# Decode rows' keys and values in column groups, and scores ahead of the projection unit

### Which function is being tuned?

```python
h = rmsnorm(x, norm_mix_pre)
z = h @ w_in                                  # D_MODEL 1024, every block 512 columns wide
rq, rk, rv, rg, dq, dk, dv = jnp.split(z, cuts, axis=-1)
...
rk = rope(rk.reshape(B, L, RET_HEADS, RET_DK), pos) * (RET_DK ** -0.5)
dk = rope(dk.reshape(B, L, 2 * DIFF_HEADS, DIFF_DK), pos)
...
p = jax.nn.softmax(s, axis=-1).reshape(B, DIFF_HEADS, 2, Lq, Lk)
a = p[:, :, 0] - lam * p[:, :, 1]
o = jnp.einsum('bhqk,bkhv->bqhv', a.astype(v.dtype), v)
...
mix = jnp.concatenate([ret_out, diff_out], axis=-1) @ w_out
x = x + rmsnorm(mix, norm_mix_post)
u = rmsnorm(x, norm_ffn_pre) @ w_up
f = jnp.square(jax.nn.relu(u)) @ w_down
```

### What does the change do?

The decode tile is no longer a visit of the schedule, so its four projection units (DKB, DVB, RK, RV) are gone, and with them four slots of the loop. In their place `project_dec` multiplies the 32 decode rows, with the norm's gain applied to the rows, by the raw weights, before VectorE overwrites them with the low part; each of the four heads' 128 columns goes to its own group of 32 columns of the array. The results lie packed (128 rows of 128) and are rotated, scaled, turned and unpacked by DMA from there. In TensorE's program the scores of a slot now stand ahead of the slot's projection unit. The slot orders of `maxima` on VectorE and `probs` on ScalarE are as before. The last unit of attention now ends with the loop, and the output projection takes its input blocks in another order, with the last turned piece between its parts.

```diff
-        self.visit_tile = [DEC_TILE, *own, *prev, *own, DEC_TILE, *prev, *own]
+        self.visit_tile = [*own, *prev, *own, *prev, *own]
...
+    DKB_DEC, DVB_DEC, RK_DEC, RV_DEC, RK_TURN = 6, 6, SECOND - 1, SECOND + 2, SECOND + 2
+    MIX = NU - 4
+    dec_at = {4: (DVB, (0, 1)), 5: (DVB, (2, 3)), SECOND - 3: (RK, (0, 1)), SECOND - 2: (RK, (2, 3)),
+              SECOND: (RV, (0, 1)), SECOND + 1: (RV, (2, 3))}
...
+            def project_dec(b, pieces):
+
+                u, i = DEC_UNITS.index(b), SLOT[b]
+                pe.wait_ge(s_dg, 1)
+                if b == RK:
+                    pe.wait_ge(d_exp, DB)
+                elif b == RV:
+                    pe.wait_ge(s_dk, RK_TERMS)
+                for h in pieces:
+                    pe.wait_ge(s_w[i][h], 16 * LOAD[b])
+                    for k in range(h * KT // PIECES, (h + 1) * KT // PIECES):
+                        for j in range(HEADS):
+                            last = nc.tensor.matmul(DZ[u][j * DEC:(j + 1) * DEC], xg[:, k, :], w_raw[i][:, k * N + j * HD:k * N + (j + 1) * HD],
+                                                    start=(k == 0), stop=(k == KT - 1))
+                    last.then_inc(s_dz, 1)
...
             pe.wait_ge(s_set, 2)
-            for s in range(END):
+            project_dec(DKB, range(PIECES))
+            for s in range(NU):
                 a = s - ATT
                 if (wb := att_block(a, TURN)) is not None:
                     turn_probs(*wb)
+                if (wb := att_block(a, 0)) is not None:
+                    scores(*wb)
                 if s == INTER:
                     for i in range(OWN_TILES):
                         ret_inter(i)
-                if s < NU:
-                    project(s)
+                project(s)
...
-                if (wb := att_block(a, 0)) is not None:
-                    scores(*wb)
                 if (wb := att_block(a, TURN)) is not None:
                     times_v(*wb)
...
+                if s in dec_at:
+                    project_dec(*dec_at[s])
...
-        for d in range(4):
-            for k in range(HEADS):
-                out_step(d, k)
-        for d in range(4):
-            for k in range(HEADS, KT):
-                out_step(d, k)
+        for part in (range(0, 3), range(3, 6), range(6, KT)):
+            for d in range(4):
+                for n in part:
+                    out_step(d, n)
+            if part[0] == 0:
+                self.last_turned(pe)
```

More of the change, by code:

```diff
@@ L64, in __init__ @@
         prev = list(range(PREV_TILES))
-        self.visit_tile = [DEC_TILE, *own, *prev, *own, DEC_TILE, *prev, *own]
+        self.visit_tile = [*own, *prev, *own, *prev, *own]
         self.visits = len(self.visit_tile)
-        first, again, last = 3, TILES + 3, self.visits - 2
-        self.own_visits = {DQ: (1, 2), RQ: (1, 2), RG: (last, last + 1)}
+        first, again, last = 3, DEC_TILE, self.visits - 2
+        self.own_visits = {DQ: (0, 1), RQ: (0, 1), RG: (last, last + 1)}
         self.proj = []
@@ L79, in __init__ @@
         tiles(DVB, (0, 1, 2))
-        tiles(DKB, (first,))
-        tiles(DVB, (first,))
         heads(RQ)
-        for v in range(first + 1, first + PREV_TILES - 3):
+        for v in range(first, again - 3):
             tiles(DKB, (v,))
             tiles(DVB, (v,))
-        tiles(DKB, range(first + PREV_TILES - 3, first + PREV_TILES))
-        tiles(DVB, range(first + PREV_TILES - 3, first + PREV_TILES))
+        tiles(DKB, range(again - 3, again))
+        tiles(DVB, range(again - 3, again))
         self.second = len(self.proj)
-        tiles(RK, range(TILES, TILES + 3))
-        tiles(RV, range(TILES, TILES + 3))
-        for v in range(again, again + PREV_TILES - 3):
+        tiles(RK, range(again, again + 3))
+        tiles(RV, range(again, again + 3))
+        for v in range(again + 3, last - 3):
             tiles(RK, (v,))
             tiles(RV, (v,))
-        tiles(RK, range(again + PREV_TILES - 3, again + PREV_TILES))
-        tiles(RV, range(again + PREV_TILES - 3, again + PREV_TILES))
+        tiles(RK, range(last - 3, last))
+        tiles(RV, range(last - 3, last))
         heads(RG)
@@ L121, in __init__ @@
         for v in range(self.visits):
-            self.buf[v] = v % 3 if v <= first else (v - first - 1) % 3
+            self.buf[v] = v if v < first else (v - 1) % 3
             earlier = [u for u in range(v) if self.buf[u] == self.buf[v]]
@@ L132, in __init__ @@
             self.round_at.setdefault(min(max(at + 2, start - 2), start - 1), []).append(v)
-        for v in range(first, TILES):
-            self.mean_at[self.first_of_visit[v] - 1] = v
-        self.mean_at[2], self.mean_at[3] = 1, 2
+        self.mean_tile = [*own, 0, DEC_TILE, *prev[1:]]
+        for v in range(first, again):
+            self.mean_at[self.first_of_visit[v] - 1] = v + 1
+        self.mean_at[2], self.mean_at[3], self.mean_at[5] = 1, 2, DEC_MEAN
         assert [v for s in sorted(self.round_at) for v in self.round_at[s]] == list(range(first, self.visits))
@@ L533, in spread_factors, with step, out_step @@
             last.then_inc(self.s_norm, 1)
-        def step(out, b, i, k, rows_from):
+        def step(out, b, i, k, rows_from, first, end):
             s, c = SLOT[b], k * N + i * P
-            pe.wait_ge(self.s_lo, rows_from + k + 1)
-            if k % (KT // PIECES) == 0:
-                pe.wait_ge(s_wlo, PIECES * b + 1 + k // (KT // PIECES))
+            pe.wait_ge(self.s_lo, rows_from + 1)
+            pe.wait_ge(s_wlo, PIECES * b + 1 + k // (KT // PIECES))
             for q, (w, r) in enumerate(three(w_hi[s][:, c:c + P], w_lo[s][:, c:c + P], self.rh[:, k, :], self.rl[:, k, :])):
-                last = nc.tensor.matmul(out[:, 0:COLS], w, r, start=(k == 0 and q == 0), stop=(k == KT - 1 and q == 2))
+                last = nc.tensor.matmul(out[:, 0:COLS], w, r, start=(first and q == 0), stop=(end and q == 2))
             return last
-        def out_step(d, k):
-            if k == 0:
+        def out_step(d, n):
+            if n == 0:
                 if d < KT - 1:
@@ L550, in out_step @@
                     pe.wait_ge(self.s_yc, 1)
-            last = step(self.bank[self.OUT_BANK[d]], W_OUT + d // 4, d % 4, k, 0)
-            if k == KT - 1:
+            last = step(self.bank[self.OUT_BANK[d]], W_OUT + d // 4, d % 4, self.ORDER[n], n, n == 0, n == KT - 1)
+            if n == KT - 1:
                 last.then_inc(self.s_o, 1)
-        for d in range(4):
-            for k in range(HEADS):
-                out_step(d, k)
-        for d in range(4):
-            for k in range(HEADS, KT):
-                out_step(d, k)
+        for part in (range(0, 3), range(3, 6), range(6, KT)):
[4 more added lines that the diff above has]
+                self.last_turned(pe)
         for d in range(4, KT):
-            for k in range(KT):
-                out_step(d, k)
+            for n in range(KT):
+                out_step(d, n)
         column_sums(0)
@@ L578, in tensor @@
             else:
[L579 removed]
+                pe.wait_ge(self.s_yc, KT)
             for k in range(KT):
[L581 removed]
+                last = step(self.up_bank(f), W_UP + f // 4, f % 4, k, KT + k, k == 0, k == KT - 1)
             last.then_inc(self.s_u, 1)
@@ L704, in mixing @@
     apart = place.at
+    xg = Place(nc, g["mix_at"] - 4 * KT * DEC)("dec_rows", [P, KT, DEC])
     first = Place(nc, apart)
+    packed_early = first.at + 3 * 4 * HEADS * N
     kc = [first(f"cache_kT{i}", [P, HEADS, N]) for i in range(2)]
@@ L712, in mixing @@
     qrope = first("q_rope", [P, 2, 2, COLS])
-    assert first.at <= g["mix_at"], (first.at, g["mix_at"])
+    dec_rope = [first("dec_k_rope", [P, 96]), Place(nc, (first.at + 511) // 512 * 512)("dec_ret_rope", [P, 192])]
+    assert first.at <= g["mix_at"] - 4 * KT * DEC, (first.at, g["mix_at"])
     third = Place(nc, g["third_at"])
     qRs, qup = third("ret_q_sin", [P, HEADS, COLS]), third("ret_q_decay", [P, HEADS, COLS])
-    ob = Place(nc, g["third_at"] + 8 * SEQ)("dec_o_blocks", [P, DB, HD])
-    p = [Place(nc, g["third_at"] + 8 * SEQ * i)(f"probs{i}", [P, 2, SEQ]) for i in range(2)]
+    ob = third("dec_o_blocks", [P, DB, HD])
+    p = [Place(nc, g["third_at"] + 8 * SEQ * (1 - i))(f"probs{i}", [P, 2, SEQ]) for i in range(2)]
     second = Place(nc, apart)
@@ L732, in mixing @@
     sfin = Place(nc, second.at + 8 * N)("final_state", [P, N])
+    packed_at = second.at + 4 * N
     ra01, ra11, ra00 = (second(f"ret_scoresT{n}", [P, N]) for n in ("01", "11", "00"))
@@ L737, in mixing @@
     assert second.at <= g["mix_at"], (second.at, g["mix_at"])
+    packed = [[Place(nc, at)(f"dec_packed{i}", [P, 5, HD])[:, n, :] for n in range(5)] for i, at in enumerate((packed_early, packed_at))]
     upper = g["mix_at"] + 4 * HEADS * COLS
@@ L760, in mixing @@
     s_hi, s_lo = sem("rows_hi"), sem("rows_lo")
```

(121 more changed lines are left out.)

157 lines of the change are left out of this document (96 added, 61 removed).

### What does the profiler show before the change?

One profiled execution on the slowest core, in us unless ns is written; L12 is line 12 of the kernel. 1 busy time (PEld: TensorE's weight loads), 2 busy tenths in 40 slices (PEclk: granted clock), 3 DMA queues, 4 the chain that ended last, 5 costly groups with the idle time before them and its releaser, 6 DMA issues.

```text
span 818.4 us, 15224 instructions; the slowest of 8 cores (812.6 to 818.4 us)
## 1 busy us (share of the span) xinstructions
PE 774.5 (95%) x4969; PEld 661.3 (81%) x4969; DVE 400.7 (49%) x680; ACT 340.6 (42%) x708; POOL 188.0 (23%) x203
## 2 busy tenths in 40 slices
PE   4999999999998899999999999999889899999994
PEld 2878777777786567788787777789889899999994
DVE  4665242222235746543455543646546778754422
ACT  5552333333425433423433443425554645544420
POOL 0312140101120241312332241432423332210000
PEclk9999999999999999999999999999989999999998
DMA  8977998876548431132212112046463365456501
GB/s 244 298 228 219 291 283 252 231 223 201 149 120 225 141 94 51 44 91 64 71 58 83 57 44 90 11 156 206 157 219 104 105 206 161 160 197 202 182 30 52
DMA packets 55049, 122.74 MB, mean 150 GB/s; under 512 B 7520, under 2 KB 27872, under 8 KB 52800
## 3 DMA queue, kind: packets, MB, share of 16 engines
q1 hardware_dynamic: 54976, 121.78, 47.8%
HBM read 109.54 MB, written 11.16 MB: 147 GB/s over the span
## 4 chain that ended last, share of the span: by engine, by line
PE 76%; ACT 6%; DVE 6%; issue 5%; DMA 3%; POOL 2%; DVEq 0%; SPq 0%; ACTq 0%; POOLq 0%
PE bank L1684 38%; PE bank L542 13%; PE bank L598 11%; PE bank L1762 3%; PE bank L1740 3%; ACT probs L1223 3%; PE bank L1751 2%; ACT rows_hi L1170 1%; DMA k_scratch<-kT_out 1%; DVE w_lo L317 1%; DVE small_values L1451 1%; PE bank L1787 1%; DMA x<-xt 1%; PE bank L1811 1%; ACT v L1185 1%
## 5 line engine op out<-in xcount | busy, mean ns | idle before, releaser
L1684 PE MATMUL bank<-w_hi,rows_hi 128*128 128x512 f32 (+1 forms) x544 | 220.8, 406 | 12.5 <-DVE w_lo L317 12.5
L1684 PE MATMUL bank<-w_lo,rows_hi 128*128 128x512 f32 (+1 forms) x544 | 214.6, 394 | 0.0
L1684 PE MATMUL bank<-w_hi,rows_lo 128*128 128x512 f32 (+1 forms) x544 | 214.4, 394 | 0.0
L1684 PEld LDWEIGHTS bank<-w_hi,rows_hi 128*128 128x128 f32 (+1 forms) x544 | 100.7, 185 | 44.0 <-issue 22.0
L1684 PEld LDWEIGHTS bank<-w_hi,rows_lo 128*128 128x128 f32 (+1 forms) x544 | 100.8, 185 | 25.8 <-issue 0.8
L1684 PEld LDWEIGHTS bank<-w_lo,rows_hi 128*128 128x128 f32 (+1 forms) x544 | 101.1, 186 | 22.4 <-issue 0.5
L1380 DVE TENSOR_TENSOR rows_lo<-x,rows_hi 128x1024 fp32r<-128x1024 f32 (+2 forms) x36 | 43.0, 1197 | 154.8 <-ACT rows_hi L1170 154.7
L1083 POOL TENSOR_TENSOR rotated<-cos_term,sin_term 128x512 f32<-128x512 f32 (+1 forms) x34 | 45.6, 1340 | 276.4 <-DVE sin_term L1401 276.3
L317 DVE SCALAR_TENSOR_TENSOR w_lo<-w_raw,gains,w_hi 128x512 fp32r<-128x512 f32 x120 | 87.7, 798 | 34.9 <-ACT w_hi L305 34.5
L542 PE MATMUL bank<-cols_hi,w_hi 128*128 128x260 f32 x320 | 92.4, 289 | 5.5 <-POOL cols_lo L410 2.9
L542 PE MATMUL bank<-cols_lo,w_hi 128*128 128x260 f32 x320 | 91.2, 285 | 0.0
(11 more groups left out here) (212 smaller groups left out, 1209.4 us busy)
## 6 DMA issues: line engine op xcount, KB each, us to landing
w_raw<-wblk SPq DMA_DIRECT2D x100, 512.0 KB, 6.8
x<-xt SPq DMA_DIRECT2D x30, 512.0 KB, 3.9
x_rows<-xr SPq DMA_DIRECT2D x16, 512.0 KB, 9.0
cache_kT<-kct SPq DMA_DIRECT2D x8, 1024.0 KB, 8.7
cache_v<-vct SPq DMA_DIRECT2D x8, 1024.0 KB, 8.8
k_scratch<-kT_out SPq DMA_DIRECT2D x16, 256.0 KB, 4.2
v_scratch<-v SPq DMA_DIRECT2D x16, 256.0 KB, 6.1
k_raw<-k_scratch SPq DMA_DIRECT2D x16, 256.0 KB, 3.7
```

The lines of the kernel that those rows point to most:

```text
L1684: last = nc.tensor.matmul(out, x, w, start=(k == 0 and q == 0), stop=(k == KT - 1 and q == 2))
```

### How long did it take before?

| what | value |
|---|---|
| time, median of 3 runs | 821.97 us |
| time of the profiled execution | 819.99 us |
| its span (slowest core) | 818.4 us |
| PE busy | 774.5 us (95%) |
| DVE busy | 400.7 us (49%) |
| ACT busy | 340.6 us (42%) |
| POOL busy | 188.0 us (23%) |
| PE idle before scores (L1740), for ACT exponentials (L1223) | 9.9 us in 13 waits |
| PE idle before projections (L1684), for DVE weight parts (L317) | 12.5 us in 2 waits |

### Did it help?

Run time went up by 20.9%.

The changed kernel takes 992.21 us (median), the kernel before 820.38 us; the ratio is 1.2093 (95% interval 1.2074 to 1.2113). It is slower by some 172 us.

What follows compares the result with a forecast made beforehand. The prediction took TensorE, busy 95% of the span, to set the end nearly everywhere. Its terms, 820 - 15 (decode) + 134 (waits) - 10 (already waited) + 8 (clock), gave about 937 us; it predicted 935 us, range 898 to 970.

Steps and rivals of the forecast that it cites:

- The term of the waits: TensorE idle between turning and moved scores, until the exponentials end: 37 + 97 = 134 us, 10 us of it already waited.
- The term that was mis-sized: Idle TensorE also loses granted clock: some 8 us added, citing 13 busy us of 15 at 0.89.
- The term of the decode part: Four decode projection units, 22.7 us, become `project_dec` products, 8.1 us: some 15 us saved, program start included.
- The strongest way to the other side: In attention slots, exponentials finish before the turning, VectorE and ScalarE no longer behind; only the decode saving left, about 806 us.

### Why the direction was right and the size wrong

The change made the kernel 172 us slower (992.2 against 820.4 us); 115 us had been forecast (935 us, with a range of 898 to 970).

**The cause of the outcome.** The program is a loop over slots, and in each of them TensorE has one unit of projection (24 matmuls). In the kernel before, this unit of 5.7 us stood between the turning (transposing) of a joined map and the next scores on TensorE. In that time VectorE and ScalarE, which take their work in a fixed order, got through what the last projection had left them and then through the maxima and exponentials of the last scores, whose banks the next scores need. The change puts the scores ahead of the projection unit but leaves maxima and exponentials where they were, behind the end of the last projection. So TensorE stands still while they are made: it waited 139.6 us in 31 waits before the scores, against 9.9 us in 13. With the scores alone put back the kernel took 810.4 us, so their place costs 181.8 us of 992.2; with the scores alone moved in the kernel before it took 1005.8 us, 185.7 us more than 820.05. And it is the order on the other two engines, not the place as such: with the scores left at the slot's beginning, and the maxima and exponentials of 24 of the 32 blocks brought into the slot of their own scores, it took 843.6 us and 28.7 us of waits were left.

**The term of the waits was nearly right.** The prediction read from the trace of the kernel before how far the exponentials ended behind the turning, 2.3 us in slots with rotation terms and 6.5 us in slots with a row tile, and got 134 us in 31 slots. The second reading is a small slip: its rows give 465.36 - 458.22 - 0.4 = 6.7 us, and with that the sum of the waits is 138 us. After the change two neighbouring slots show waits of 2.13 and 6.68 us, and the sum is 139.6 us.

**The term that was mis-sized is the clock.** The prediction put 8 us on it, without a working, beside one stretch of the kernel before in which TensorE was busy 13 of 15 us and the granted clock was 0.89. After the change the clock granted over the whole attention is 0.81. Behind most of the waits the projection's matmuls come 0.43 us apart, later 0.23 us, and a unit of 24 takes 7.15 us on the mean against 5.75 us with the scores put back: 31 units x 1.40 = 43 us. The scores run at the lower clock too: their busy time in the attention is 42.3 us against 29.2 us. Over the whole execution, with the same 5123 instructions, TensorE is busy 815.2 us against 761.9 us with the scores put back. So the term measured 53 us where the prediction had 8 us, and this is the step that failed. The stretch that it named held the price already. It has a single wait of TensorE, of 1.9 us until 294.30, and behind it the clock fell (window; busy us of PE, PEld, DVE, ACT, POOL; granted clock; DMA):

```profile
PE bank L1701 <- POOL ret_kg L1092: 1.9, 1, 1.9
294.00:297.00 3.00, 2.58 (x15) 1.95 (x16) 1.89 (x3) 0.00 (x0) 3.00 (x2) 0.71 0.53 196
297.00:300.00 3.00, 3.00 (x11) 2.36 (x11) 1.27 (x2) 2.68 (x7) 3.00 (x4) 0.72 0.29 77
```

An estimate from the stretch: 12.97 busy us at 0.89 hold 12.97 x 0.11 = 1.4 us of lost clock, for one wait of 1.9 us; 31 such waits give 44 us. With the clock at 44 us the forecast's sum would have been 973 us.

Two runs that filled the waits with matmuls of no use show that this is clock and not a slower matmul for another reason. With part of each wait filled the kernel took 968.1 us, with nearly all of it 953.9 us; a unit fell to 6.41 and 5.76 us, and the granted clock rose to 0.93 and 0.98. That is 38 us at least, and some 53 us when one adds the 14.8 us by which the added matmuls held the scores back. The Trainium skill, in TensorE: Matmul & The Clock Gate, section "Part 1: The HAM clock gate", states that the slow level is the default and activity releases the fast one; the trace agrees, with 0.43 us for each matmul after a wait and 0.23 us once the unit has run for some time.

**The term of the decode part was too large.** The prediction counted 15 us saved: four units of 5.67 us against four of 2.0 us. But the whole change without the move of the scores gained 9.7 us (interval 7 to 12). In the profiled executions TensorE is busy 12.6 us less by it (774.5 to 761.9 us) and idle 1.3 us more (43.9 to 45.2 us). The price of a half unit, 1.01 us, held later on; but the first decode unit, at the kernel's start, came in quarters of 1.08 us each, and all four units were busy 10.8 us, not 8. In the first 240 us the change gained nothing: the last product with the cached values there starts at 231.20 us before and at 234.50 us after, though two decode units are gone ahead of it. TensorE now waits 11.8 us for raw weights and 5.5 us for low weight parts, in place of 12.5 us for low parts. In the second of these waits VectorE stands in front of the low parts for the queries' copy by DMA. That copy took 4.0 us to land before and 13.1 us after (core 6 before, core 5 after; what, queue, count, size, us to landing; then the issues, start and length):

```profile
q_sin<-q_cos SPq DMA_DIRECT2D x4, 130.0 KB, 4.0
52.07 2.90 SPq L933 DMA_DIRECT2D q_sin<-q_cos  x4
57.82 0.91 SPq L901 DMA_DIRECT2D cache_kT<-kct  x1
```

```profile
q_sin<-q_cos SPq DMA_DIRECT2D x4, 130.0 KB, 13.1
50.13 1.76 SPq L295 DMA_DIRECT2D w_raw<-wblk  x4
52.65 0.78 SPq L928 DMA_DIRECT2D cache_kT<-kct  x1
54.09 2.48 SPq L960 DMA_DIRECT2D q_sin<-q_cos  x4
```

The DMA engines were as good as full at that time in both kernels (their busy share is 0.96 from 52 to 58 us before, 1.0 from 54 to 70 us after), so it is not how busy they are that differs. What the issues show is the order: the copy now stands behind four weight transfers, issued up to 4 us ahead of it, and behind the cached keys, which before were issued 6 us later than the copy. That this order made the copy late, and that the wait ate part of the saving, was read from the traces; no run tested it.

**The sum, as measured.** Without the move of the scores the kernel takes 820.1 - 9.7 = 810.4 us. Between that profiled execution and the changed one TensorE is idle 129.1 us more (45.2 to 174.3 us) and busy 53.3 us more: 810.4 + 129.1 + 53.3 = 992.8 us, against 992.2 us. The idle time grew by less than the waits before the scores (133.9 us), for other waits became shorter by 5.7 us. Held against the forecast's sum of 937 us, the miss is 45 us of clock, 5 us of waits and 5 us of the decode part.

**The strongest way to the other side** was that the exponentials would be done before the turning, for 806 us. They never were: 31 blocks of 32 waited.

### What carries over to other kernels?

Before an instruction is moved ahead in one engine's program, look where its releaser stands in the other engines' programs: work moved ahead without the work that frees its buffer turns cover into waits, and the size of each can be read in the old trace as the distance from the new place to the end of the releaser. If TensorE will then stand still once in every round, price the clock for every gap, from a gap in the old trace and what the matmuls behind it took (24 of them went from 5.75 to 7.15 us on the mean here). And a saving of matmuls counts only up to what else feeds that stretch: where the DMA engines are full, see which transfers the change issues ahead of the one that is waited for.

### What was unexpected of the hardware?

A wait as short as 2.13 us was followed by matmuls 0.43 us apart: 497.90, 498.33 and 498.75 us in the timeline of core 5 after. Other short waits left the clock alone, as one of 2.23 us at 467.24 us, where the scores took 0.97 us and the unit behind them 5.68 us. A wait of 6.7 us lay 14 us back in both cases, so that does not tell them apart, and what does stays open. In all, 5 of the 31 units were spared:

```profile
467.24 0.97 PE bank L1868 x6
468.21 5.68 PE bank L1790 x24
...
482.08 1.65 PE bank L1868 x6
483.73 6.95 PE bank L1790 x24
```

And added work can pay: 24 us were won by 376 matmuls (752 records) that compute nothing of use, and the granted clock rose from 0.81 to 0.93 with them.
